# First-head prologue of a hybrid mLSTM and DeltaNet layer: gates from the raw input, another order of units

### What does this kernel compute?

```python
def rmsnorm(x, w):
    xf = x.astype(jnp.float32)
    y = xf * lax.rsqrt(jnp.mean(xf * xf, axis=-1, keepdims=True) + EPS)
    return (y * w.astype(jnp.float32)).astype(x.dtype)

def mixer(...):
    proj = jnp.einsum('btd,dc->btc', u, w_in).astype(f32)          # 2048 -> 8192 + 4 x 8 gate columns
    mq, mk, mv, mo, mi, mf, gq, gk, gv, gz, ga, gb = _split_cols(proj, IN_SIZES)
    li, lf = mi + b_i, jax.nn.log_sigmoid(mf + b_f)
    (C1, n1, m1), hm = chunked_scan(mlstm_chunk, (C0, n0, m0), (qm, heads(mk), heads(mv), li, lf), lead, chunk)
    hm = rmsnorm(hm, m_norm) * jax.nn.sigmoid(heads(mo))
    qkv, buf1 = causal_conv(jnp.concatenate([gq, gk, gv], axis=-1), buf0, conv_w)
    lg = -jnp.exp(A_log) * jax.nn.softplus(ga + dt_bias)
    beta = jax.nn.sigmoid(gb)
    S1, og = chunked_scan(gdn_chunk, S0, (qg, kg, heads(cv), lg, beta), lead, chunk)
    og = rmsnorm(og, g_norm) * jax.nn.silu(heads(gz))
    return jnp.einsum('btc,cd->btd', jnp.concatenate([hm, og], -1), w_out), (C1, n1, m1, S1, buf1)

def decoder_layer(...):
    u = rmsnorm(x, norm_pre_mix)
    mo, new_st = mixer(u, st, ...)
    x = x + rmsnorm(mo, norm_post_mix)
    u = rmsnorm(x, norm_pre_ffn)
    g, up = _split_cols(jnp.einsum('btd,df->btf', u, w_gate_up), (D_FF, D_FF))
    return x + rmsnorm(jnp.einsum('btf,fd->btd', jax.nn.silu(g) * up, w_down), norm_post_ffn), new_st
```

### Which lines change?

- The gate projection no longer uses split operands. The raw input (not yet scaled) is multiplied in fp32 with gate weights that DVE has scaled by the norm's weights; even and odd k tiles go to two column halves of TensorE. ACT copies the sums, and one fp32 matmul with a constant table adds the halves and spreads the rows to their places.
- TensorE gets matmuls on a constant tile (`keep_busy`) ahead of, between and behind the gate matmuls.
- The first head's units come in the order GK, T0, GV, T1, T2, T3, MK, MV (before: T0, GK, T1, T2, T3, GV, MK, MV); the first is loaded in two halves. The constants' table is issued behind MK, the small tables behind T0.
- The sum of squares is added down to two tiles ahead of its matmuls (before: four). POOL takes `u_own`, half of these additions, and some of the gate rows; ACT takes the row copies; splits and row work are ordered anew on DVE and ACT.
- Own columns of the first head are transposed at part 28 (before 18), the rows broadcast at part 33 (31), the token columns made at part 37 (34). In all later heads the first tap of k comes ahead of the own columns on ACT.

```diff
 T_UNITS, GK, GV, MK, MV = (0, 2, 3, 4), 1, 5, 6, 7
+FIRST_ORDER = (GK, T0, GV, T1, T2, T3, MK, MV)
 TQ_AT = 18
-ROWS_AT = 31
-COLS_AT = 34
+FIRST_TQ_AT = 28
+ROWS_AT = 33
+COLS_AT = 37
...
         @block.gpsimd
-            pool.memset(wg_hi[:, :, :].bitcast(F32), 0.0)
-            pool.memset(wg_lo[:, :, :].bitcast(F32), 0.0).then_inc(*a_pool.step("wgz"))
+            pool.memset(warm[:, :], 1.0 / P).then_inc(*a_pool.step("warm"))
...
+            for q in range(4):
+                pool.wait_ge(x_in[q], 16)
+                pool.tensor_tensor(four(u_own, q), four(x_t, q)[:, :, TU - HQ:TU], norms[:, 4 * q:4 * q + 4].unsqueeze(2).to_broadcast([P, 4, HQ]),
+                                   ALU.mult).then_inc(*a_pool.step(f"uo{q}"))
+            for q in range(2):
+                need(pool, (a_act, 0, f"sq{q}"))
+                pool.tensor_tensor(x_t[:, 4 * q:4 * q + 2, :], x_t[:, 4 * q:4 * q + 2, :], x_t[:, 4 * q + 2:4 * q + 4, :], ALU.add).then_inc(*a_pool.step(f"ad{q}"))
...
         @block.scalar
-                if q == 0:
-                    act.wait_ge(gates_in, 16)
-                    need(act, (a_pool, 0, "wgz"))
-                    for n in range(4):
-                        ins = act.activation(wg_hi[:, :, QUAD * n:QUAD * n + H], wg_raw[:, :, H * n:H * n + H], ACT.Copy)
-                    ins.then_inc(*a_act.step("wgh"))
+            for half in range(2):
+                split_hi(act, unit(0, GK), half)
             for q in range(4):
-                a(f"sq{q}", four(x_t, q), four(x_t, q), ACT.Square, (a_dve, 0, f"xn{q}"), dep=False)
-            for half in range(2):
-                split_hi(act, GK, half)
+                a(f"sq{q}", four(x_t, q), four(x_t, q), ACT.Square, (a_dve, 0, f"xn{q}"), (a_pool, 0, f"uo{q}"), (a_pe, 0, "sums"), dep=False)
+            a("sums", gates[0:GATE_SUMS, :], psum[0:GATE_SUMS, 7, 0:TU], ACT.Copy, dep=False)
+            split_hi(act, unit(0, GV), 0)
...
         @block.tensor
             def squares(q):
-                need(pe, (a_dve, 0, f"ae{q}"))
-                return mm(psum[:, 3, 0:TU], mean, x_t[:, 4 * q, :], q == 0, q == 3)
+                need(pe, (a_dve if q else a_pool, 0, "af"))
+                return mm(psum[:, 3, 0:TU], warm[:, 0:P], x_t[:, 8 * q, :], q == 0, q == 1)
...
-            need(pe, (a_dve, 0, "wgl"))
+            def keep_busy(n):
+                mm(psum[:, 5, 0:n], warm[:, 0:P], warm[:, 0:n])
+
+            need(pe, (a_pool, 0, "warm"))
+            for _ in range(3):
+                keep_busy(512)
+            need(pe, (a_dve, 0, "wgn"))
             for k in range(KT):
                 if k % 4 == 0:
-                    need(pe, (a_dve, 0, f"xn{k // 4}"))
-                ins = all_tokens(psum[0:GATE_ROWS, 7, 0:TU], wg_hi[:, k, :], wg_lo[:, k, :], k, k == 0, k == KT - 1)
-            ins.then_inc(*a_pe.step("gates"))
-            for part in range(DONE[T0]):
+                    if k:
+                        keep_busy(256)
+                    pe.wait_ge(x_in[k // 4], 16)
+                rows = slice(LO * (k % 2), LO * (k % 2) + 4 * H)
+                ins = mm(psum[rows, 7, 0:TU], wg_raw[:, k, :], x_t[:, k, :], k < 2, k >= KT - 2)
+            ins.then_inc(*a_pe.step("sums"))
+            for _ in range(3):
+                keep_busy(256)
+            for part in range(8):
                 unit_part(0, part)
-            pe.wait_ge(const_in, 16)
-            for q in range(4):
+            pe.wait_ge(spread_in, 16)
+            need(pe, (a_act, 0, "sums"))
+            mm(psum[0:GATE_ROWS, 4, 0:TU], spread_r[:, :], gates[0:GATE_SUMS, :]).then_inc(*a_pe.step("gates"))
+            for q in range(2):
                 ins = squares(q)
             ins.then_inc(*a_pe.step("ss"))
...
         @block.vector
             for q in range(4):
-                dve.wait_ge(x_in[q], 16)
-                a(f"uo{q}", tt, four(u_own, q), four(x_t, q)[:, :, TU - HQ:TU], norms[:, 4 * q:4 * q + 4].unsqueeze(2).to_broadcast([P, 4, HQ]),
-                  ALU.mult, dep=False)
                 need(dve, (a_act, 0, f"uh{q}"))
                 for k in range(4 * q, 4 * q + 4):
                     ins = stt(u_hl[:, k, 1, :], x_t[:, k, :], norms[:, k:k + 1], u_hl[:, k, 0, :].bitcast(F32), ALU.mult, ALU.subtract)
                 ins.then_inc(*a_dve.step(f"xn{q}"))
-                if q == 0:
-                    need(dve, (a_act, 0, "wgh"))
...
+                if q >= 2:
+                    split_lo(dve, unit(0, GK), q - 2)
```

More of the change, by code:

```diff
@@ L126, in constant_tables @@
     scan = np.stack([np.broadcast_to(1 - start, (H, T)), np.broadcast_to(1 - tile_start, (H, T))], 1)
+    spread = np.zeros((GATE_SUMS, GATE_ROWS))
+    for n in range(4):
+        for r in range(H):
+            spread[[n * H + r, LO + n * H + r], QUAD * n + r] = 1
     f = lambda x: np.ascontiguousarray(x, dtype=np.float32)
-    return f(np.concatenate(out, 1)), at, joins, f(scan)
+    return f(np.concatenate(out, 1)), at, joins, f(scan), f(spread)
 def valid_rows(core):
@@ L183, with unit, parts_of_head @@
 T0, T1, T2, T3 = T_UNITS
+FIRST_ORDER = (GK, T0, GV, T1, T2, T3, MK, MV)
 DONE = [2, 10, 12, 14, 16, 24, 32, 40]
 TQ_AT = 18
-ROWS_AT = 31
-COLS_AT = 34
+FIRST_TQ_AT = 28
+ROWS_AT = 33
+COLS_AT = 37
+def unit(h, kind):
+    return 8 * h + (FIRST_ORDER.index(kind) if h == 0 else kind)
+def parts_of_head(h):
+    return [(kind, at) for kind in (FIRST_ORDER if h == 0 else range(8)) for at in range(2 if kind in T_UNITS else 8)]
 RAW_SLOTS, HI_SLOTS = 12, 2
@@ L216 @@
 RAW_AT, RAW_BEFORE = places(RAW_SLOTS, LATE_RAW, (MIX_AT,) + STATES_AT)
-RAW_USE = [RAW_AT[:u + 1].count(RAW_AT[u]) for u in range(UNITS)]
-SPLIT = [8 * h + i for h in range(H) for i in (GK, GV, MK, MV)]
+RAW_USE = [RAW_AT[1:u + 1].count(RAW_AT[u]) for u in range(UNITS)]
+SPLIT = [unit(h, i) for h in range(H) for i in (GK, GV, MK, MV)]
 HI_COUNT = {u: 2 * n for n, u in enumerate(SPLIT)}
@@ L375, in build_layer @@
         raw_in = [sem(f"raw_in{i}") for i in range(RAW_PLACES)]
+        first_in = [sem(f"first_in{i}") for i in range(2)]
         last_in = [sem(f"last_in{i}") for i in range(LAST_PARTS)]
@@ L378, in build_layer @@
         x_in = [sem(f"x_in{i}") for i in range(4)]
-        norms_in, const_in, small_in, joins_in, gates_in, states_in, x_own_in = (sem(n) for n in (
-            "norms_in", "const_in", "small_in", "joins_in", "gates_in", "states_in", "x_own_in"))
+        norms_in, spread_in, const_in, small_in, joins_in, gates_in, states_in, x_own_in = (sem(n) for n in (
+            "norms_in", "spread_in", "const_in", "small_in", "joins_in", "gates_in", "states_in", "x_own_in"))
         rows_out, rows_in = sem("rows_out"), [sem(f"rows_in{i}") for i in range(2)]
         stored, states_out, y_stored, ffn_pads = sem("stored"), sem("states_out"), sem("y_stored"), sem("ffn_pads")
[L384 to L388, removed]
+        a_pool = Steps(sem("a_pool"), "warm eps uo0 uo1 uo2 uo3 ad0 ae0 ad1 ae1 af zst zcs pads zcol li0 li1 ngg kh cg")
+        a_act = Steps(sem("a_act"), "uh0 uh1 uh2 uh3 sq0 sq1 sq2 sq3 sums ln r ea abs exp ln1 bexp eg end gown egi bc iexp em wl kh hb")
+        a_dve = Steps(sem("a_dve"), "clear wgn xn0 xn1 xn2 xn3 ad2 ae2 ad3 ae3 af gates gb z0 z1 an lf lb sp lfv lgv bsc gsc c t8 mx ng msc rown it wlp wls"
+                      + " gbr nb selr mo cols")
+        a_pe = Steps(sem("a_pe"), "sums gates ss hb cols")
         ev = Steps(sem("ev"), "t tqq tqs tqz tqm")
@@ L440, in split_hi @@
                 act.wait_ge(unit_done, HI_BEFORE[u] + 1)
-            act.wait_ge(*arrival(u, 0))
+            act.wait_ge(*arrival(u, half if u == 0 else 0))
             at = HALVES[half]
@@ L514, in _ @@
                     sp.dma_start(raw[RAW_AT[u]][:, a:b], src[:, a:b]).then_inc(arrival(u, n)[0], 16)
-                if u == 0:
+                if u == unit(0, MK):
                     sp.dma_start(cst[:, :], A["table"]).then_inc(const_in, 16)
-                if u == 1:
+                if u == unit(0, T0):
                     for dst, name in ((convw, "convw"), (conv_in, "conv_in"), (row_c, "scan"),
@@ L579, in store_states @@
                 pool.dma_start(O["p_states"][:, h, :], p_states[:, h, :]).then_inc(states_out, 16)
-            cached_rows(0)
-            need(pool, (a_dve, 0, "egi"), (a_act, 0, "end"), (a_act, 0, "iexp"))
+            need(pool, (a_dve, 0, "z1"))
+            pool.wait_ge(small_in, 16 * SMALL)
+            pool.tensor_tensor(li[:, FRONT:T], quad(gates, 0), valid[:, 0, :], ALU.mult).then_inc(*a_pool.step("li0"))
+            need(pool, (a_pool, 0, "li0"))
+            pool.tensor_tensor(li[:, FRONT:T], li[:, FRONT:T], valid[:, 1, :], ALU.add).then_inc(*a_pool.step("li1"))
+            cached_rows(0)
+            need(pool, (a_dve, 0, "gsc"), (a_pool, 0, "li1"), (n_pool, 0, "pad"))
+            pool.tensor_scalar(src_of(2)[:, 0:T], g_row[:, :], -1.0, None, ALU.mult).then_inc(*a_pool.step("ngg"))
+            for x, z in ((0, P), (P, 2 * P), (2 * P, T - DEC), (T - DEC, T)):
```

(70 more changed lines are left out.)

57 lines of the change are left out of this document (27 added, 30 removed).

### What did one profiled run look like?

How to read it: one execution, slowest core, us unless ns; L and a number is a source line. 1 busy time by engine, 2 the same in 40 slices (tenths; PEclk the granted TensorE clock), 3 DMA queues, 4 the chain that set the end, 5 groups by cost and what they waited for, 6 DMA issues and landing times.

```text
span 839.9 us, 11392 instructions; the slowest of 8 cores (834.4 to 839.9 us)
## 1 busy us (share of the span) xinstructions
PE 714.3 (85%) x4472; PEld 432.5 (51%) x4472; DVE 283.0 (34%) x723; ACT 222.6 (27%) x570; POOL 40.2 (5%) x113
## 2 busy tenths in 40 slices
PE   4899999999999999999989899776666766766676
PEld 3696988879797887879354233121111111111122
DVE  6855664746566574645242200000000000000002
ACT  6543544635444452543222110000000000000001
POOL 1021010101010020100100000000000000000000
PEclk9999999999999999999999899999999999999998
DMA  8999956563736655473999999999999999999993
GB/s 257 338 308 344 292 173 234 161 224 117 257 135 164 227 171 204 122 292 112 284 340 324 338 345 347 334 345 338 350 334 348 334 349 334 349 336 349 343 341 149
DMA packets 34522, 231.85 MB, mean 276 GB/s; under 512 B 4653, under 2 KB 5045, under 8 KB 7333
## 3 DMA queue, kind: packets, MB, share of 16 engines
q1 hardware_dynamic: 33013, 227.43, 78.7%
q0 software_dynamic: 1312, 3.65, 2.9%
q10 hardware_dynamic: 144, 0.04, 0.0%
HBM read 228.62 MB, written 2.49 MB: 275 GB/s over the span
## 4 chain that ended last, share of the span: by engine, by line
PE 55%; DMA 38%; ACT 3%; DVE 2%; SPq 1%; issue 1%; ACTq 0%; DVEq 0%
PE psum L843 32%; DMA raw<-in_w_gate_up 23%; DMA raw<-in_w_down 12%; PE psum L847 8%; PE psum L849 7%; PE psum L848 7%; DMA raw<-in_w_in 3%; ACT sg L621 1%; ACT whi L443 1%; SPq L514 1%; SPq L521 0%; PE psum L967 0%; PE psum L1071 0%; PE psum L1059 0%; DVE wlo L449 0%
## 5 line engine op out<-in xcount | busy, mean ns | idle before, releaser
L843 PE MATMUL psum<-raw,u 128*36 128x512 f32 x656 | 157.8, 614 | 64.4 <-DMA raw<-in_w_gate_up 61.3
L847 PE MATMUL psum<-u_hl,whi 128*128 128x276 f32 x512 | 162.7, 318 | 2.9 <-DVE wlo L449 2.9
L849 PE MATMUL psum<-u_hl,wlo 128*128 128x276 f32 x512 | 149.3, 292 | 0.0
L848 PE MATMUL psum<-u_hl,whi 128*128 128x276 f32 x512 | 149.0, 291 | 0.0
L843 PEld LDWEIGHTS psum<-raw,u 128*36 128x36 f32 x656 | 35.3, 114 | 182.4 <-DMA raw<-in_w_gate_up 111.3
L847 PEld LDWEIGHTS psum<-u_hl,whi 128*128 128x128 f32 x512 | 98.0, 191 | 11.9 <-issue 6.8
L848 PEld LDWEIGHTS psum<-u_hl,whi 128*128 128x128 f32 x512 | 98.0, 191 | 0.0
L849 PEld LDWEIGHTS psum<-u_hl,wlo 128*128 128x128 f32 x512 | 97.5, 191 | 0.0
L843 PE MATMUL psum<-raw,fh 128*36 128x512 f32 x304 | 71.9, 598 | 25.8 <-DMA raw<-in_w_down 25.8
L1189 DVE TENSOR_SCALAR gu_rows<-psum,r_ffn 36x512 f32<-36x512 f32 x11 | 8.3, 757 | 240.6 <-PE psum L843 240.6
L449 DVE TENSOR_TENSOR wlo<-raw,whi 128x1024 fp32r<-128x1024 f32 x64 | 80.1, 1259 | 6.5 <-ACT whi L443 6.4
(11 more groups left out here) (252 smaller groups left out, 747.3 us busy)
## 6 DMA issues: line engine op xcount, KB each, us to landing
raw<-in_w_gate_up SPq DMA_DIRECT2D x82, 1024.0 KB, 32.6
raw<-in_w_in SPq DMA_DIRECT2D x64, 1024.0 KB, 7.8
raw<-in_w_down SPq DMA_DIRECT2D x37, 1024.0 KB, 32.9
raw<-in_w_out SPq DMA_DIRECT2D x16, 1024.0 KB, 6.6
raw_states<-in_w_down SPq DMA_DIRECT2D x6, 1024.0 KB, 32.7
raw_states<-in_w_gate_up SPq DMA_DIRECT2D x6, 1024.0 KB, 33.0
x_t<-in_x_t SPq DMA_DIRECT2D x4, 552.0 KB, 8.8
bcast<-gate_rows POOLq DMA_DIRECT2D x7, 202.5 KB, 6.1
```

Source lines behind the costliest of these rows:

```text
L843: return pe.matmul(out, a, b, start=start, stop=stop, skip_group_check=True)
L847: pe.matmul(out, w_high, u_hl[:, k, 0, :], start=start, stop=False)
L848: pe.matmul(out, w_high, u_hl[:, k, 1, :], start=False, stop=False)
L849: return pe.matmul(out, w_low, u_hl[:, k, 0, :], start=False, stop=stop)
```

### How long did it take before?

| what | value |
|---|---|
| time, median of 3 runs | 844.94 us (844.41 to 893.72) |
| profiled execution, its own time | 841.75 us |
| its span, slowest core (core 2) | 839.9 us |
| spans of the eight cores | 834.4 to 839.9 us |
| PE busy | 714.3 us (85%) |
| DVE, ACT, POOL busy | 283.0, 222.6, 40.2 us |
| moved by DMA | 231.85 MB, 276 GB/s on average |

### What happened to the run time?

The kernel needs nearly the same time, 0.20% more.

| | before | after |
|---|---|---|
| time, median of 20 runs | 844.48 us | 845.64 us |
| ratio after to before | | 1.0020 (95% interval 1.0013 to 1.0028) |
| span of the slowest core in the profile | 839.9 us | 843.2 us |

A forecast was written before the change was run, and what follows sets the result against it. PE was taken as the limit up to about 440 us. An earlier first head, mostly given back at the second head's GV load and by clock loss, summed to about 0; 2 us faster was said: 842.8 us, range 835.5 to 848.

The forecast's parts named there:

- The first key unit can begin near 18.5 us: Prologue on PE: the first key unit, loaded first, begins near 18.5 us instead of 23.75 us, 5 us gained.
- The first head's projections end 8 to 9 us earlier, near 54 us instead of 62.5: First head on PE: earlier key unit, no 2.3 us idle near 36.5 us, no half clock (some 4 us), less moved work.
- The key unit's earlier start is 5 us gained, and moved work takes back 2 to 3 us: Prologue on PE: 5 us gained; work moved behind the squares and the later transpose cost 2 to 3 us.
- Most of the gain is given back at the second head's GV weights, 70.0 us against 72.3, a gain of 2.3 us left: Load landing at 66.8 us, then high split, low split and join: the waiting matmul at 70.0 us, 2.3 us gained.
- The loads are less rigid than this, so 2 us faster: Whole kernel: the sum was about 0; a chance of less rigid loads was taken as 2 us faster.
- The change moves no byte earlier: DMA loads: the second head's GV weights still land at 66.8 us, the same arrival as before.
- TensorE idles some 6 us at the load and its clock may halve: PE at the second head's GV weights: some 6 us idle; halved clock loses up to 4 us, taken at 60%, about 2.4 us.
- The rival, a late row chain and a low clock, 847 us: First head: clock drops for all 9 us and POOL's row chain delays the token columns, 847 us; no separate chance given.

### Why was the prediction wrong?

It said 842.8 us, 2 us faster; the kernel took 845.64 us against 844.48 us, 0.2% slower. The time lay in its range, the direction was wrong.

The main cause of the outcome: two chains end at the first head's transposes of values, the later one counts on each core, and the change made both longer. One chain goes from the end of the first head's projections on, 17.5 us of steps before and 18.75 us after; the projections ended at a median of 60.2 us instead of 58.5, since the squares wait for GpSimd's additions (2.06 us) and the clock falls to half behind that wait. The other goes from the landing of the second head's GV weights, 10.6 us in both kernels; they landed at 67.5 us instead of 66.4. So the transposes came at 79.0 us instead of 77.0, and TensorE's first feed-forward matmul 2.2 us later. Taking out one chain's loss alone was not enough: with all additions of the squares on VectorE again the projections ended at 58.7 us and the kernel still took 1.0019 of the kernel before. That the load holds the steps is shown by a pair of runs: the changed kernel with three waits of its prologue taken out took 1.0031; with the same prologue and the splits of those weights moved behind part 14 of the first head's recurrence it took 0.9977. The kernel before with those splits moved took 0.9987, so even then the new prologue gains nothing clear of noise.

- **The first key unit can begin near 18.5 us**: right, 16.8 to 18.6 us by core.
- **The first head's projections end 8 to 9 us earlier, near 54 us instead of 62.5**: this is the step that failed. They ended at 58.9 to 61.3 us, median 60.2; and the mark to compare with was not 62.5 us. That was the one core that sets the time; the median core before was done at 58.5 us. The sum took the idle time and the half clock behind it from that core, too: 2.3 us and 0.50 there, 0.9 to 1.4 us and full clock on five others.
- **The key unit's earlier start is 5 us gained, and moved work takes back 2 to 3 us**: the second term was too small, and that is most of why the step above failed. T0 and the squares, 4.0 us ahead of the key unit before, only changed places with it, and in their new place they wait for GpSimd's additions: 2.06 us of TensorE's time on a typical core (core 5), and a clock that falls to half (2.71 us for T0 against 1.92). Together with the squares (2.07 us) that is 6.8 us behind the key unit. And the row work, which began at 29.9 us behind the squares instead of 24.5 us (core 5), stood ahead of the splits of MK, so the wait at GV came back at MK with 0.9 to 2.2 us.
- **Most of the gain is given back at the second head's GV weights, 70.0 us against 72.3, a gain of 2.3 us left**: right as a mechanism, wrong in size. On six of eight cores before, the first transposes already came 10.6 us after the load landed, to 0.01 us: the gain open there was zero. The 2.3 us were the slack of the slowest core (2.6 us by the same distance).
- **The loads are less rigid than this, so 2 us faster**: the prediction's own sum was about 0, and no row stood behind the 2 us added to it. They decided the direction, and the runs showed the load as rigid as the sum had it.
- **The change moves no byte earlier**: right, and it moved them later: by 60 us its cores had taken in 0.18 to 0.30 MB less, and the load landed at a median of 67.5 us against 66.4. The first unit's two-piece load seems to be a part of that (17.79 MB in one piece, 17.60 to 17.67 MB in two, 17.90 MB before); the rest is open.
- **TensorE idles some 6 us at the load and its clock may halve**: the changed kernel was too slow to idle there. With three waits of its prologue taken out it did, for 0.7 to 3.7 us, and on the four cores with 2.3 us and more the granted clock was 0.50 behind it.
- **The rival, a late row chain and a low clock, 847 us**: the right direction. The row work did come late, and the clock fell to half for a stretch on seven of eight cores (five behind the wait for the additions, two at MK) against two before, but the late token columns were not the cause: with them and the rows back at their places the stretch behind the projections was shorter by 0.14 of 1.25 us.
- **Not in the prediction at all**: GpSimd's work slows VectorE's. A VectorE instruction of 0.26 us took 1.02 us beside a GpSimd instruction of 0.66 us that multiplies two tensors, in the path from the projections to the recurrence. That is 0.76 us of the 1.25 us by which this stretch grew.

The Trainium skill, page "SBUF — State Buffer", section "Who interferes with whom", states that a VectorE instruction with two inputs in SBUF contends with a GpSimd instruction that reads SBUF, and not with one that only writes it. The trace agrees: 1.02 us instead of 0.26 beside the reading instruction, and 0.77 us for three others beside memsets, which write only (0.78 us before).

### What carries over to other kernels?

Where a step only changes places with another, charge it in full at its new place. Read the wait that a shortened stretch runs into on every core, not on the slowest alone: a fixed distance (10.6 us here) from a load's landing to a later step, the same on core after core, says that the load sets the pace there and that work saved ahead of it is worth nothing. Where an engine works through its list in order, put the split of a late load behind the steps that don't need it before you make anything ahead of it faster; here that was worth 0.5% with the shortened prologue, and only 0.1%, within noise, in the kernel before. And count work moved to GpSimd twice: for its own slower time, if something waits for it, and for what it takes from VectorE beside it.

### What did the runs show of the hardware?

- VectorE's five additions of 128x552 and 128x276 elements took 5.0 to 6.0 us beside GpSimd's five; its ten without them took 5.42 us, eight 4.58 us.
- VectorE's instruction of 0.26 us took 1.02 to 1.05 us beside GpSimd's product of two tensors on all cores of seven changed kernels; three instructions of the row work took 1.37 us alone and 2.12 to 2.14 us beside two instructions of GpSimd that read tensors. Three of the recurrence (`dec`) took 0.77 us beside its memsets, as in the kernel before (0.78 us), and 1.19 us beside the product.
- In one execution TensorE's clock fell to half behind an idle time of 2.15 us on one core and stayed full behind 2.16 us on another (cores 6 and 2 of the changed kernel); in the kernel before it fell behind 1.85 us on core 7 and stayed full behind 2.00 us on core 4. A wait of this length is no sure price.
- With the DMA engines' busy share at 0.96 to 1.00 on every core of both, the bytes moved from 15 to 25 us differed by 7% (306 and 328 GB/s, one execution each) with the first unit in pieces of 4 KB or 8 KB a partition. The busy share does not show it.
